# A two-layer decoder step on one core: linear attention's outputs with tokens on partitions, hidden activations in padded pairs of chunks, and a head that starts two chunks at a time

### What does this kernel compute?

```
layer 0:  h = rms_norm(x);  z = h @ w_in_even
          attention over a window of 128 (16 heads, 4 key heads, QK-norm, RoPE, sinks)
          and a gated short convolution;  x += concat @ w_out_even
          x += (silu(h @ w_gate) * (h @ w_up)) @ w_down          (width 5632)
layer 1:  h = rms_norm(x);  z = h @ w_in_odd
          gated linear attention, 4 heads, key width 128, value width 256, chunks of 64:
             o_intra = tril(qd kd^T) v ;  o_inter = qd S(chunk start) ;  S = decay * S + delta
             for the 8 samples:  S = exp(g) * S + k v^T ;  o = q S
             out = rms_norm(o over the 256 values) * silu(gate)
          and a causal pooling mixer;  x += concat @ w_out_odd
          x += SwiGLU as above
```

### What was edited?

Four things change.

1. **Hidden activations in pairs.** `hh`, `hl` (and with them `oF`) take the layout of `xh`, `xl`: two chunks in 2304 bytes; `hl` now begins at a multiple of 256 as well. Room for it comes from splitting the constants (`cst_e`, `conv_st` to `qd` and `pst` go into the regions).
2. **Linear attention.** `gla_out` puts tokens on partitions: the masked scores `attS` and the queries are the weights (64 columns), values and states (256 columns) the moving side; 7 matmuls of 256 columns in place of 14 of 64. `dec_out` does two matmuls with 16 weight columns (a query in one of them, zeros in the others) and 256 moving columns, which accumulate over the 16 steps, so that sample outputs are rows. ACT squares and sums along the free dimension (`accum_out`), the inverse root is of 128x9 numbers, and `out_T` behind steps 59 and 63 turns the outputs back, multiplied by diagonal matrices that hold the inverse roots. `out_sum` and the large inverse root go.
3. **The head.** x comes two chunks at a time, each pair followed by its unit, unit 0 in two halves on two queues; ACT and DVE split pair by pair; PE runs 12 matmuls of ones first. `norm_sum(0)` comes behind unit 7 in place of 5 and reads one summed tile (two matmuls of 132 columns in place of four of 264). Group 1 of layer 0's input uses banks 4 to 7, so it starts without waiting for the inverse root; the first q tile's steps come 1 to 2 units later, and PE waits for `rot_read` ahead of unit 16.
4. **Convolution.** The third tap and the product of the first half of the convolution move from units 46 and 48 to 50 and 51, and what follows them to 52 and 53.

```diff
-        hh = put("hh", [P, FC, T], after("wlo"), F32R)
-        hl = put("hl", [P, FC, T], after("hh"), F32R)
+        hh_t = put("hh", [P, FC // 2, PAIR], after("wlo"), F32R)
+        hl_t = put("hl", [P, FC // 2, PAIR], after("hh"), F32R)
+        hh, hl = (z[:, :, 0:2 * T].rearrange("p a (b t) -> p a b t", b=2) for z in (hh_t, hl_t))
...
+            load_x(0)
+            sp.dma_start(raw[:, 0, COLS:2 * COLS], w_even[P:2 * P, 0:COLS]).then_inc(raw_head, 16)
...
+            pe.wait_ge(ms_done, 2)
+            for k in range(12):
+                pe.matmul(ps[:, 7, 0:P], ones[:, :], ones[:, :], start=True, stop=True)
...
             def norm_sum(m):
+                pe.wait_ge(acc_sum, m + 1)
                 if m == 0:
-                    pe.wait_ge(acc_done, 3)
-                    chunks = 4
+                    for k in range(2):
+                        mm = pe.matmul(ps[:, k, T:T + T // 2], ones[:, :], acc4[:, 0, k * (T // 2):(k + 1) * (T // 2)], start=True, stop=True)
...
-                unit(U_EVEN + u, xh, xl, 2 * j, 0, j == 0, j == IN_UNITS - 1, single=True,
-                     taken=(3 * g - 2, G_EVEN + g) if g and j == 0 else None)
-                if u == 5:
+                if g == 2 and j == 0:
+                    pe.wait_ge(rot_read, 1)
+                unit(U_EVEN + u, xh, xl, 2 * j, 4 if g == 1 else 0, j == 0, j == IN_UNITS - 1, single=True,
+                     taken=(3 * g - 2, G_EVEN + g) if g > 2 and j == 0 else None)
+                if u == 7:
                     norm_sum(0)
...
             def gla_out(h):
-                for e in range(2):
-                    for n in range(NCH):
-                        r, q = CH * (n % 2), n // 2
-                        out = ps[:, 4 if n % 2 == 0 else 7, e * P + q * CH:e * P + (q + 1) * CH]
-                        c0 = h * GDV + e * P
-                        mm = pe.matmul(out, vtok[r:r + CH, q, c0:c0 + P], attS[r:r + CH, 2 * h + q, :],
-                                       start=True, stop=n == 0)
-                        if n:
-                            mm = pe.matmul(out, st[:, h % 2, n - 1, e * P:(e + 1) * P], qg[:, h, n * CH:(n + 1) * CH],
-                                           start=False, stop=True)
+                for q in range(2):
+                    for first in (True, False):
+                        for p in range(2):
+                            n, r = 2 * q + p, CH * p
+                            out = ps[r:r + CH, 7 if h % 2 else 4, q * GDV:(q + 1) * GDV]
+                            if first:
+                                mm = pe.matmul(out, attS[r:r + CH, 2 * h + q, :], vtok[r:r + CH, q, h * GDV:(h + 1) * GDV],
+                                               start=True, stop=n == 0)
+                            elif n:
+                                mm = pe.matmul(out, qg[:, h, n * CH:(n + 1) * CH], st[:, h % 2, n - 1, :], start=False, stop=True)
...
             def dec_out(q):
-                    for e in range(2):
-                        h = 2 * hp + k
-                        c = (2 * h + e) * NB + b
-                        mm = pe.matmul(ps[:, 7, c:c + 1], sgl[:, q % 4, k, e * P:(e + 1) * P], qsamp[:, h, b:b + 1],
-                                       start=True, stop=True)
+                    h, r = 2 * hp + k, CH * k
+                    mm = pe.matmul(ps[r:r + 2 * NB, 7, 0:GDV], qz[:, h, 2 * NB * b:2 * NB * (b + 1)], sgl[:, q % 4, k, :],
+                                   start=q == 0, stop=q == 2 * NB - 1)
...
+            def out_T(half):
+                for t in range(4):
+                    h, e = 2 * half + t // 2, t % 2
+                    hp, r = h // 2, CH * (h % 2)
+                    for q in range(2):
+                        pe.matmul(ps[:, 4 + t, q * P:(q + 1) * P], oT[h][:, q * GDV + e * P:q * GDV + (e + 1) * P], dgo[:, 2 * h + q, :],
+                                  start=True, stop=True)
+                    mm = pe.matmul(ps[:, 4 + t, TP:T], dS[r:r + 2 * NB, e * P:(e + 1) * P], dgd[r:r + 2 * NB, NB * hp:NB * (hp + 1)],
+                                   start=True, stop=True)
...
-                if s == 59:
+                if s == 57:
                     dve.wait_ge(ostd, 1)
-                    own(refine(vf[:, :, :], ubuf[:, :, :], sq4, vf[:, :, :]))
+                    own(refine(oroot, ovar, osum, oroot))
+                    for c in range(2 * GH):
+                        dve.tensor_scalar(dgo[:, c, :], ident, oroot[:, c:c + 1], None, ALU.mult)
```

More of the change, by code:

```diff
@@ L271, in decoder_step @@
         hid_done = sem("hid_done")
-        d_first = sem("d_first")
-        d_x = [sem(f"d_x{g}") for g in range(4)]
+        d_x = [sem(f"d_x{p}") for p in range(KC // 2)]
         d_cst = sem("d_cst")
@@ L403, in split_hi @@
                 act.wait_ge(units_done, free)
-            for dst, src in zip(pieces(whi, n, True), pieces(raw, n)):
+            for k, (dst, src) in enumerate(zip(pieces(whi, n, True), pieces(raw, n))):
+                if n == 0 and k == 1:
+                    act.wait_ge(raw_head, 16)
                 ins = act.activation(dst, src, ACT.Copy)
@@ L541, in norm_sum @@
             def norm_sum(m):
+                pe.wait_ge(acc_sum, m + 1)
                 if m == 0:
-                    pe.wait_ge(acc_done, 3)
-                    chunks = 4
-                else:
[L547 to L550, removed]
+                    for k in range(2):
+                        mm = pe.matmul(ps[:, k, T:T + T // 2], ones[:, :], acc4[:, 0, k * (T // 2):(k + 1) * (T // 2)], start=True, stop=True)
+                else:
+                    mm = pe.matmul(ps[:, 4, 0:T], ones[:, :], acc4[:, 0, :], start=True, stop=True)
                 mm.then_inc(ss_done, 1)
@@ L861, in pool_mix @@
                 mm.then_inc(pm_ps, 1)
-            def out_sum():
-                pe.wait_ge(osq, 1)
-                pe.wait_ge(pml, 8)
-                pe.wait_ge(sg_ok, 16)
-                for h in range(GH):
-                    for e in range(2):
-                        q = 2 * (h % 2) + e
-                        mm = pe.matmul(ps[:, 4 + h, 0:T], ones[:, :], (sq4 if h < 2 else acc4)[:, q, :], start=e == 0, stop=e == 1)
+            def out_T(half):
+                if half:
+                    pe.wait_ge(oc_ok, 1)
+                else:
+                    pe.wait_ge(dg_ok, 1)
+                    pe.wait_ge(pml, 8)
+                    pe.wait_ge(sg_ok, 16)
+                for t in range(4):
[6 more added lines that the diff above has]
+                                   start=True, stop=True)
                 mm.then_inc(oss, 1)
@@ L919, in _ @@
                         dec_out(s - 41)
-                    if s == 58:
-                        out_sum()
+                    if s in (59, 63):
+                        out_T((s - 59) // 4)
                     for half in range(2):
@@ L1208, in _ @@
                         act.wait_ge(go_ps, h + 1)
-                        to = oF[:, 2 * h:2 * h + 2, 0:TP].rearrange("p e (q r c) -> p e q r c", q=2, r=2)
-                        for r, bank in ((0, 4), (1, 7)):
-                            ins = act.activation(to[:, :, :, r, :], ps[:, bank, 0:TP].rearrange("p (e q c) -> p e q c", e=2, q=2), ACT.Copy)
+                        out = ps[:, 7 if h % 2 else 4, :]
+                        act.activation(oT[h], out, ACT.Copy)
+                        if h:
+                            act.wait_ge(go_ok, h)
+                        for q in range(2):
+                            ins = act.activation(sqj[:, :], out[:, q * GDV:(q + 1) * GDV], ACT.Square,
+                                                 accum_out=osum[:, 2 * h + q:2 * h + q + 1])
+                            if q == 0:
+                                own(ins)
                         ins.then_inc(go_ok, 1)
@@ L1317, in norm_factor, with take @@
                 dve.wait_ge(rstd_done, m + 1)
-            def take(G, dst, scale, tiles=4, done=None):
+            def take(G, dst, scale, tiles=4, done=None, bank=0):
                 for t in range(tiles):
```

336 lines of the change are left out of this document (189 added, 147 removed).

### Where does the old version spend its time?

The page is one execution under the profiler, slowest core; times in us unless marked ns, Lnnn a source line. Parts: engine busy times, 40 slices in busy tenths (PEclk is TensorE's granted clock), DMA queues, the critical chain, the costliest instruction groups (busy, mean ns, idle before and its releaser), DMA issues.

```text
span 2257.8 us, 43613 instructions
## 1 busy us (share of the span) xinstructions
PE 2237.8 (99%) x18226; PEld 2214.4 (98%) x18226; DVE 1217.8 (54%) x1294; ACT 952.4 (42%) x1059; POOL 18.1 (1%) x20
## 2 busy tenths in 40 slices
PE   7999999999999999999999999999999999999999
PEld 7999999999999999999999999999999999999999
DVE  5777556555555554444465366564555555544443
ACT  6545345334343434444353335454444334343332
POOL 0000000000000000000000020000000000000000
PEclk9999999999999999999999899999999999999999
DMA  6654465655555565555564384555565655555553
GB/s 210 234 174 138 129 189 173 193 180 184 182 182 183 171 194 178 181 180 171 188 197 142 124 249 152 187 179 184 169 196 175 190 180 184 181 183 187 189 189 128
DMA packets 217579, 405.13 MB, mean 179 GB/s; under 512 B 15440, under 2 KB 29392, under 8 KB 217312
## 3 DMA queue, kind: packets, MB, share of 16 engines
q1 hardware_dynamic: 201360, 384.94, 54.4%
q10 hardware_dynamic: 16112, 18.63, 2.5%
HBM read 395.67 MB, written 9.93 MB: 180 GB/s over the span
## 4 chain that ended last, share of the span: by engine, by line
PE 96%; DVE 1%; ACT 1%; DMA 1%; issue 0%; SPq 0%; ACTq 0%; DVEq 0%
PE ps L515 61%; PE ps L521 30%; DMA raw<-in_w_in_even 1%; PE ps L849 1%; PE ps L820 0%; PE ps L817 0%; ACT whi L405 0%; DVE wlo L414 0%; PE ps L859 0%; PE ps L596 0%; PE ps L887 0%; PE ps L614 0%; PE ps L605 0%; PE ps L550 0%; ACT xh L956 0%
## 5 line engine op out<-in xcount | busy, mean ns | idle before, releaser
L414 DVE TENSOR_TENSOR wlo<-raw,whi 128x1024 fp32r<-128x1024 f32 (+1 forms) x746 | 885.1, 1201 | 832.0 <-ACT whi L405 830.9
L405 ACT ACTIVATE whi<-raw 128x1024 fp32r<-128x1024 f32 (+1 forms) x746 | 765.2, 1038 | 906.1 <-PE ps L521 886.5
L515 PE MATMUL ps<-xh,whi 128*128 128x264 f32 x3904 | 802.2, 287 | 10.7 <-ACT whi L405 9.4
L515 PE MATMUL ps<-xl,whi 128*128 128x264 f32 x3904 | 794.1, 285 | 0.0
L515 PEld LDWEIGHTS ps<-xh,whi 128*128 128x128 f32 x3904 | 606.7, 190 | 19.1 <-DVE xl L1336 8.3
L515 PEld LDWEIGHTS ps<-xl,whi 128*128 128x128 f32 x3904 | 605.5, 190 | 0.0
L521 PE MATMUL ps<-xh,wlo 128*128 128x264 f32 x3904 | 559.0, 284 | 0.0
L521 PEld LDWEIGHTS ps<-xh,wlo 128*128 128x128 f32 x3904 | 507.3, 189 | 0.0
L515 PE MATMUL ps<-hh,whi 128*128 128x264 f32 x1920 | 391.3, 285 | 1.3 <-DVE gbuf L1326 1.3
L515 PE MATMUL ps<-hl,whi 128*128 128x264 f32 x1920 | 391.4, 285 | 0.0
L515 PEld LDWEIGHTS ps<-hh,whi 128*128 128x128 f32 x1920 | 298.3, 189 | 1.5 <-issue 1.5
(11 more groups left out here) (210 smaller groups left out, 589.3 us busy)
## 6 DMA issues: line engine op xcount, KB each, us to landing
raw<-in_w_gate SPq DMA_DIRECT2D x176, 512.0 KB, 4.1
raw<-in_w_up SPq DMA_DIRECT2D x176, 512.0 KB, 4.4
raw<-in_w_down SPq DMA_DIRECT2D x176, 512.0 KB, 3.7
raw<-in_w_in_even SPq DMA_DIRECT2D x72, 512.0 KB, 4.2
raw<-in_w_in_odd SPq DMA_DIRECT2D x66, 512.0 KB, 3.7
raw<-in_w_out_odd SPq DMA_DIRECT2D x32, 512.0 KB, 4.1
raw<-in_w_out_even SPq DMA_DIRECT2D x16, 512.0 KB, 4.6
raw<-in_w_out_even SPq DMA_DIRECT2D x32, 256.0 KB, 4.1
```

Source lines behind the costliest of these rows:

```text
L405: ins = act.activation(dst, src, ACT.Copy)
L414: ins = dve.tensor_tensor(dst, src, hi.bitcast(F32), ALU.subtract)
L515: pe.matmul(ps[:, bank + t, 0:T], whi[:, s, c:c + P], r[k0 + kk], start=first and kk == 0 and m == 0, stop=False)
```

### How fast was the old version?

| | |
|---|---|
| median of 3 runs (lowest, highest) | 2253.87 us (2252.63, 2259.41) |
| the profiled execution's own time | 2259.57 us |
| its span, first to last instruction | 2257.8 us |
| TensorE (PE) busy | 2237.8 us, 99% |
| VectorE (DVE) busy | 1217.8 us, 54% |
| ScalarE (ACT) busy | 952.4 us, 42% |
| mean granted TensorE clock | 0.992 |
| moved by DMA | 405 MB, 179 GB/s |

### Faster or slower?

The kernel now needs 1.6% less time.

The changed kernel takes 2219.34 us (median of 4 runs, 2217.64 to 2221.91) against 2253.96 of the kernel before (median of 4 runs): ratio 0.9843, 95% interval 0.9824 to 0.9862. In five further runs its median was 2218.53. The profiled execution took 2219.41 us (span 2217.3) against 2259.57, which is 40.2 less; the prediction's sum was 39.2.

The account below looks back on a forecast made before the run. The prediction took PE, busy for 99% of the span, as the bound; its terms summed to -39.2 us, giving 2220.4 from the profiled 2259.6, or 2214.7. It took 2217, range 2206 to 2232.

Parts of the forecast that it names:

- the head: Layer 0's start: earlier data, full clock in unit 0, cheaper `norm_sum(0)`; group 1 at 30.1 us, not 44.59: -14.5.
- the pace: Matmuls on `hh`, `hl` go from 0.1221 to 0.1200 us each, over 240 units: -12.0, bounds -12.0 and 0.
- `gla_out`: Layer 1's input stage: four outputs at 2.6 us each, 10.4 in place of 26.4, low clock gone: -16.0.
- two ends: Whole time: 2220 if the 5.7 us between profiled execution and median are part of what goes, 2214.7 if not.
- the rival: Layout changes nothing: 0.1221 comes from something else, such as the regions or the `hh`-`hl` distance; 2229 us, chance 0.10.
- `dec_out`: Sixteen sample outputs at 0.77 us in place of 0.81: -0.6, bounds 0.6 each (-3.4) and +5.6.
- `out_T`: Two new turns of outputs at 3.6 us each, changes of shape 0.17 each, `out_sum` (3.36) gone: +3.8.
- I expect no wait in the first eight units: Head: data, ACT and DVE keep up with PE's 2.88 us per unit, so PE does not wait there.
- `qk_sum(1)`: Layer 0, behind unit 16: its input counted ready 1.5 us after the unit's end; wait taken as +1.0.
- `out_T(0)`: Inverse root ready about 9.7 us after unit 56, PE there after 9.2: wait +0.4, bounds 0 and +3.
- the wait at the end of the stage: Layer 1's input stage: PE's 1.29 us wait for the emptying of its first bank goes: -1.3.
- The convolution's move: Convolution steps move under a PE that did not wait there: 0; without that cover, a cost under 1 us.

Follow-up runs that it names:

- experiment 1: Changed kernel with `hh`, `hl`, `oF` back at chunks 1056 bytes apart in the same regions, `hl` 128 bytes further: 2231.41 us.
- experiment 2: Changed kernel with `hh` and `hl` both beginning 64 bytes beyond a multiple of 256, pairs kept: 2231.12 us (one run).
- experiment 3: Changed kernel with `whi` and `wlo` beginning 64 bytes later, `hh` and `hl` staying at multiples of 256: 2219.35 us (one run).
- experiment 5: Changed kernel with `hh` and `hl` both beginning 128 bytes beyond a multiple of 256, pairs kept: 2236.66 us (one run).
- Experiment 7: Kernel before, with each 64-column `gla_out` in two halves one unit apart: 2250.01 us against 2255.24 of the kernel before, ratio 0.9974.
- experiment 8: Changed kernel with `out_T`'s eight products of 128 rows first, then the four of 16 rows: 2216.32 us (one run).
- experiment 6: Changed kernel without the 12 matmuls of ones at the start: 2222.49 us (4 runs).
- experiment 10: Changed kernel with experiment 8's order, `out_T` one step later, second q tile's sum, root, refinement and rotation one unit later: 2216.03 us.
- experiment 12: Experiment 10's kernel with layer 0's samples' steps in halves, then second q tile's root, refinement and rotation a unit earlier: 2210.98 us, ratio 0.9802 to before.

### Why was the prediction right?

The time came within 2.3 us of the forecast. The large terms (the head, the pace, `gla_out`) held in mechanism and size. Some of the closeness is luck: four terms came out 2.8 us too late in all and five 4.2 us too early, and 2217 was taken between two ends, of which the upper fitted. By its steps:

**The pace of `hh`, `hl`.** 12.6 us against 12.0. Of the rival, the region fell by experiment 1 and the distance between the two by experiment 2, the weights' part by experiment 3, and experiments 2 and 5 show that the offset of a chunk within 256 bytes matters. By the Trainium skill (SBUF — State Buffer, Operand start alignment) a start at a multiple of the element size is all that is asked for; the section says that this is about legality and that its runs timed nothing. The starts of experiments 2 and 5 are legal by it and cost 11.5 and 14.5 us in the stages that read `hh` and `hl`, so a legal start isn't always a fast one.

**`gla_out`.** 16.6 against 16.0: 2.5 us each against 2.6. Pairs of products on two halves of the array overlap fully: a run of four instructions of 256 columns takes 0.58 us (1210.08 - 1209.50), and a run of two, with one half in use, 0.57 (1210.65 - 1210.08). The prediction's 0.43 and 0.17 make 0.60 for the same run. The falls of the clock went, as said; the reason given (products more like those of `attend`) was not what the runs showed. Experiment 7 keeps the 64-column products and loses the falls by breaking the stretch. That the new `gla_out` loses them by being 2.5 us long in place of 4.3 fits this but isn't shown apart from its new shape; none of the eleven traces with it has a fall there.

**`dec_out`.** The term was mis-sized: 0.16 each against 0.04, so 2.6 in place of 0.6, towards the stated good bound of 3.4. A `dec_out` costs 0.81 - 0.16 = 0.65 where 0.77 was worked out; with the prediction's 0.43 for the pair of products that leaves 0.11 for each of its two changes of shape in place of 0.17.

**`out_T`.** 4.2 against 3.8. The changes of shape, to 16 rows and back, were under-priced at 0.17: experiment 8 gives 0.22 each. The Trainium skill (TensorEngine Tiling (Array Packing), Key Properties) says that a change of tiling mode drains the array; experiment 8 agrees that it costs, with that number, and shows that ordering equal shapes together saves it; the drain itself no run shows.

**The head.** 13.4 against 14.5. The start came at 6.26, earlier than the 6.6 said. Then the eight units were not free of waits: unit 1 began 0.31 late, unit 3 0.27, and `norm_sum` 0.66 behind unit 7's end, 0.50 of it idle for the squares. From the first matmul to group 1 it is 24.9 us in place of 23.5. It is the step "I expect no wait in the first eight units" that failed. The matmuls of ones did what was said: unit 0 took 3.19 with them and 5.39 without; how much of that reaches the end experiment 6 leaves open.

**Waits.** `qk_sum(1)` 1.6 against a count of 1.5 of which 1.0 was taken; `out_T(0)` 1.1 against 0.4, within its bounds; the wait at the end of the stage went, 1.5 against 1.3. The convolution's move, put at 0 since PE "did not wait there", gave 0.8: the reading was wrong, PE did wait there in the kernel before, 1.0 us ahead of unit 48 for a bank that DVE empties into `ubuf`.

```profile
177.74 0.48 PE L515 MATMUL ps<-xh,whi 128*128 128x264 f32 x2 [1.01 <-DVE ubuf L1326]
```

**Profiled time and median.** The two profiled executions differ by 40.2 us, the medians by 34.6. The prediction left open whether the 5.7 us between the profiled execution of before and its median were part of what goes. They were: in nine later runs of the kernel before, the mean granted clock and the time go together, from 2252.78 us at 0.995 over 2255.4 to 2256.1 at 0.994 and 0.993 to 2258.77 at 0.992, and experiment 7's 1.7 falls against three in the profile is 4 us. So 2220 was the better end, and 2217 was between the two.

### What carries over to other kernels?

When PE is never idle, read the distance between starts in each stage and compare stages with the same instruction: 0.1221 against 0.1199 us was 12.6 us, and it hung on where the moving operand starts within 256 bytes. Small products between large ones are best kept short and apart: in or just behind a stretch of 4.3 us the clock fell in some executions, at 3.1 us a fall, and with the same products in halves of 2.2 us it did not. Moving a late step away from its wait helps only if the list behind it has room (experiment 10 exchanged two waits for a longer one); look at what the engine does next before moving.

### What did the runs show of the hardware?

The pace of a matmul of 264 columns in FP32R depends on where the moving operand's chunks start: in the same window of the down projection 0.1199 us at 0 and 32 bytes beyond a multiple of 256, 0.1218 at 64 and 96, 0.1221 at 128 and 160 and with chunks at all multiples of 32; a shift of the weights by 64 bytes changes nothing. Why is left open, and so is why the output projections lose more than the down projections at 128 and 160. No other offsets were tried.

The spread between executions of one kernel goes here for the most part with the falls of the clock. The kernel before varies from 2252.8 to 2258.8 us in the nine runs beside experiment 12 (2249.6 to 2259.4 over all 43); the kernel of experiment 12, with mean clock 1.000 in every run, from 2210.66 to 2211.03. Not all of it does: experiment 10 varies by 4.0 us with a mean clock of 0.998 in every run, and waits, such as those ahead of `pool_mix`, come and go as well.
